# Hybrid pooling and attention layer on one core: the pooling mixer's trailing sums computed on DVE

## The chip, the cores and the metric

The kernel runs on one core of a Trainium2 chip. A core has five engines with an instruction queue each: TensorE (PE, matrix products), VectorE (DVE), ScalarE (ACT), GpSimd (POOL) and SyncE (SP, which here only starts transfers). Each engine takes its own queue strictly in order, and the queues are tied together by semaphores: an instruction that waits for one holds up everything behind it on its engine. The metric is the device time of one execution in microseconds, as the median of several runs.

## The reference, cut to what matters

One layer of a streaming encoder works on 16 meta frames and 1024 frames of width 2048, in f32. After an RMS norm, one projection gives pooling values, pooling gates, queries, keys, values and attention gates. The pooling mixer takes, for each group of 256 channels, a trailing mean over 2, 4, 8 or 16 frames, subtracts the frame itself and applies a linear map:

```python
for gi, w in enumerate(POOL_WINDOWS):          # (2, 4, 8, 16)
    cg = cs[..., sl]                           # running sum of the frames
    lower = jnp.pad(cg, ((0, 0), (w, 0), (0, 0)))[:, :l]
    outs.append((cg - lower) / cnt - vf[..., sl])
mixed = jnp.einsum('blgc,gcd->blgd', d, pool_w)
...
mixed = concatenate([silu(pg) * pool_out, silu(ag) * attn_out])
h = h + mixed @ w_out
```

The attention is grouped-query attention over the own chunk of 64 frames, the one before it and the meta frames, with a sink per head.

## The kernel before

**Tiling.** Channels lie on the 128 partitions and frames along the free dimension. Frames are done in two halves of 512, which the code counts as h = 0 and 1; 16 meta (or carried) columns stand in front, so a pooling tile has 528 columns. In each half, the projection runs first over keys and values, then over eight query tiles, then over four groups g = 0 to 3. A last stage multiplies the mixed rows of both halves by `w_out` in seven products of half size, in two passes.

**Precision.** PE multiplies in a reduced format (fp32r), so each operand is split into a high part, rounded by ACT, and a low part, the difference, made by DVE: `raw` gives `wh` and `wl`. Each product takes three matmuls, high by high, high by low and low by high.

**A group.** It has 24 weight blocks, four to a tile: two attention gates (blocks 0 to 7), two pooling value tiles (8 to 15, jj = 0 and 1), two pooling gates (16 to 23). Between the blocks, PE does the attention of four units u (four chunks of two heads each): scores behind block 4u + 3, transposes of the probabilities behind block 4u + 8, products with the values behind block 4u + 10. After block 23 it maps the pooled values with `pool_w`, which needs both tiles' pooled values in high and low parts.

**The order of the work.** ACT and DVE have a table of places for each group, written out by hand: `todo[s]` lists what is done at place s, behind the split of weight block s + 3. On DVE there stand for unit u the row maxima (place 4u + 4), the normalised probabilities (`normalise`, 4u + 6, its last tile is `pnm`), the low parts of the transposed probabilities (`p_low`, 4u + 9, tiles `pt` and `pm`) and the unit's gated output (`o_out`, 4u + 11, tiles `o_part`, `scr`, `mixed`). The transposes of unit u on PE wait for `normalise` of u and for `p_low` and `o_out` of u - 1; the value products wait for `p_low` of u.

**The pooling values.** ACT copies a finished tile from PSUM into `pv[jj]` at places 12 and 16 (`pv_out`). POOL, told by the semaphore `s_pve`, keeps the last 16 columns (`pv_last`, first half only), scales the tile by the row factors `rb` (L567), and adds it to itself shifted by 1, 2, 4, 8 columns (L575), g + 1 times in group g, so that a window of 2, 4, 8 or 16 frames results. The last add signals `s_sum`. DVE takes the mean minus the frame (`pooled`, L1188, places 15 and 20), ACT rounds it (`d_high`, places 16 and 21, tile `d_h`), DVE makes the low part (`d_low`, places 17 and 22).

POOL also starts the transfers that add blocks of `w_out` in device memory (`weight_sums`, tiles `wsum`), placed behind its sums; the last stage reads them.

Of the kernel before, what the change touches and what calls it, by code (L numbers as in the profile page):

```python
# [18 lines left out]
META = 16  # L19
# [3 lines left out]
COLS = META + HALF  # L23
# [11 lines left out]
GROUPS = 4  # L35
# [5 lines left out]
ONE = 1  # L41
# [47 lines left out]
def hymba_layer(nc, xcat, norm_g, w_in, w_out, pool_w, vecs, consts, out):  # L89
    f32, f32r, bf16 = mybir.dt.float32, mybir.dt.float32r, mybir.dt.bfloat16  # L90
    ACT = mybir.ActivationFunctionType
    ALU = mybir.AluOpType
# [3 lines left out]
    with ctx:  # L96
# [3 lines left out]
        def sem(name):  # L100
            return ctx.enter_context(nc.semaphore(name))
# [19 lines left out]
        def sbi(name, shape, dt=f32):  # L121
            return inner.enter_context(nc.sbuf_tensor(name, shape, dt))
# [11 lines left out]
        pv_last = sbi("pv_last", [P, PAIRS, META])  # L134
# [55 lines left out]
        rb, gate_t, r_eps = row_buf[:, 0:COLS], row_buf[:, COLS:COLS + HALF], row_buf[:, COLS:2 * COLS]  # L190
# [24 lines left out]
        pv = [scr[:, 3136:3664], scr[:, 3664:4192]]  # L215
        v_all = scr[:, 4192:5216].rearrange("p (c n) -> p c n", c=NCH)
        psum_w = [scr[:, 5216:5744], scr[:, 5744:6272]]
# [45 lines left out]
        s_rb = sem("s_rb")  # L263
# [19 lines left out]
        s_pvr = sem("s_pvr")  # L283
        s_pvl = sem("s_pvl")
# [25 lines left out]
        s_pve = sem("s_pve")  # L310
        s_add = sem("s_add")
        s_sum = sem("s_sum")
        s_d = sem("s_d")
# [200 lines left out]
        @block.gpsimd  # L514
        def _(pool):
            for first in from_one:
                pool.sem_inc(first, ONE)

            pool.memset(kT[:, :], 0.0).then_inc(s_init, 1)
            pool.memset(vT[:, :], 0.0).then_inc(s_init, 1)  # L520
            pool.memset(vm[:, :, :].bitcast(f32), 0.0).then_inc(s_init, 1)
            pool.memset(pm[:, :].bitcast(f32), 0.0).then_inc(s_init, 1)
            pool.memset(pnm[:, :, :], 0.0).then_inc(s_init, 1)

            WSUMS = ((T5, "B11", False), (T5, "B12", True), (T6, T5, False), (T6, "B22", True),
                     (T4, T6, False), (T4, "B21", True), (T7, "B12", False), (T7, "B22", True))

            def weight_sums(place):  # L530
                kind, take, add = WSUMS[place // 2]
                p = place % 2
                if add:
                    pool.wait_ge(s_t[kind], 64)
                elif take in (T5, T6):
                    pool.wait_ge(s_t[take], 128)
                for i in range(2):
                    rows = slice(i * HALF, (i + 1) * HALF)
                    if take in (T5, T6):
                        src = wsum[take, p, rows, :]  # L540
                    else:
                        a, b = int(take[1]) - 1, int(take[2]) - 1
                        src = w_out[a * HK * P + i * HALF:a * HK * P + (i + 1) * HALF,
                                    (2 * p + b) * BLK:(2 * p + b + 1) * BLK]
                    if add:
                        pool.dma_start(wsum[kind, p, rows, :], src, accum_op=ALU.add).then_inc(s_t[kind], 16)
                    else:
                        pool.dma_start(wsum[kind, p, rows, :], src).then_inc(s_t[kind], 16)

            chained = 0  # L550
            for h in range(HALVES):
                for i in range(2):
                    pool.wait_ge(s_blk, ONE + h * IN_BLKS + KV_BLKS + 8 + 12 * i)
                    weight_sums(8 * h + i)
                for g in range(GROUPS):
                    for jj in range(2):

                        pool.wait_ge(s_pve, ONE + (h * GROUPS + g) * 2 + jj + 1)
                        pool.wait_ge(s_d, ONE + (h * GROUPS + g) * 2 + jj)
                        if g == 0 and jj == 0:  # L560
                            pool.wait_ge(s_rb, (2, 5)[h])
                        if h == 0:
                            pool.tensor_tensor(pv_last[:, g * 2 + jj, :], pv[jj][:, COLS - META:COLS],
                                               rb[:, COLS - META:COLS], ALU.mult).then_inc(s_pvl, 1)
                            pool.wait_ge(s_pvl, g * 2 + jj + 1)
                        scaled = slice(0 if h == 0 else META, COLS)
                        pool.tensor_tensor(pv[jj][:, scaled], pv[jj][:, scaled], rb[:, scaled], ALU.mult).then_inc(s_pvr, 1)  # L567
                        pool.wait_ge(s_pvr, ONE + (h * GROUPS + g) * 2 + jj + 1)
                        src = pv[jj]
                        for lev in range(g + 1):  # L570
                            dst = psum_w[(g - lev) % 2]
                            step, lo = 2 ** lev, 2 ** (lev + 1) - 1
                            if lev:
                                pool.wait_ge(s_add, chained)
                            ins = pool.tensor_tensor(dst[:, lo:COLS], src[:, lo:COLS],  # L575
                                                     src[:, lo - step:COLS - step], ALU.add)
                            if lev < g:
                                ins.then_inc(s_add, 1)
                                chained += 1
                            else:  # L580
                                ins.then_inc(s_sum, 1)
                            src = dst
                        if g < GROUPS - 1:
                            weight_sums(8 * h + 2 + 2 * g + jj)

            for p in range(PASSES):
                one, two = slice(2 * p * BLK, (2 * p + 1) * BLK), slice((2 * p + 1) * BLK, (2 * p + 2) * BLK)
                for r in range(ROWT):
                    pool.wait_ge(s_c11, p * ROWT + r + 1)
                    pool.dma_start(out[P * r:P * (r + 1), one], c1[:, r, :]).then_inc(s_o11, 16)  # L590
                for r in range(ROWT):
                    pool.wait_ge(s_c22, p * ROWT + r + 1)
                    pool.dma_start(out[HALF + P * r:HALF + P * (r + 1), two], c22[:, r, :]).then_inc(s_o22, 16)
                    pool.wait_ge(s_c21, p * ROWT + r + 1)
                    pool.dma_start(out[HALF + P * r:HALF + P * (r + 1), one], c21[:, r, :]).then_inc(s_o21, 16)
                for r in range(ROWT if p == 0 else 0):
                    pool.wait_ge(s_c12, r + 1)
                    pool.dma_start(out[P * r:P * (r + 1), two], c1[:, r, :]).then_inc(s_o12, 16)
            for stored, count in ((s_o11, PASSES), (s_o22, PASSES), (s_o21, PASSES), (s_o12, 1)):
                pool.wait_ge(stored, 16 * ROWT * count)  # L600
# [342 lines left out]
        def _(dve):  # L943
# [9 lines left out]
            def x_low(h, k):  # L953
# [3 lines left out]
                nc.vector.scalar_tensor_tensor(low, FB[h][k % len(FB[h])], vec[:, V_G + k:V_G + k + 1], high,  # L957
                                               ALU.mult, ALU.subtract).then_inc(s_xl, 1)

            dve.wait_ge(s_vec, 16)  # L960
            dve.wait_ge(s_xt, 1)
            nc.vector.tensor_tensor(meta_g, R[2][:, 0:KT * META].rearrange("p (k c) -> p k c", c=META),
# [8 lines left out]
            for h in range(HALVES):  # L971
# [135 lines left out]
                def group(g):  # L1107
                    G = h * GROUPS + g
# [72 lines left out]
                    def gate_out(n):  # L1181
                        dve.wait_ge(s_ge[n], G + 1)
                        nc.vector.scalar_tensor_tensor(gate[n], gate_t, 1.0, gate[n],
                                                       ALU.add, ALU.mult).then_inc(s_gt[n], 1)

                    def pooled(jj):
                        dve.wait_ge(s_sum, G * 2 + jj + 1)
                        nc.vector.scalar_tensor_tensor(  # L1188
                            pv[jj][:, META:COLS], psum_w[0][:, META:COLS],
                            cst[:, bass.ds(C_INVW + g, 1)], pv[jj][:, META:COLS],  # L1190
                            ALU.mult, ALU.subtract).then_inc(s_d, 1)
# [10 lines left out]
                    todo = {s: [] for s in range(G_BLKS + 1)}  # L1202
# [8 lines left out]
                    todo[5].append((gate_out, 0))  # L1211
                    todo[8].append((gate_in, 1, R[1]))
                    todo[9].append((gate_out, 1))
                    todo[15].append((pooled, 0))
                    todo[17].append((d_low, 0))
                    todo[20].append((pooled, 1))
                    todo[22].append((d_low, 1))
                    todo[20].append((gate_in, 2, R[0]))
# [14 lines left out]
                    for s in range(G_BLKS + 1):  # L1233
# [6 lines left out]
                        if s == 1 and isinstance(g, int) and g == 0:  # L1240
                            q_norm(PAIRS - 1)

                group(0)
                group(1)
                group(2)
                group(3)

# [91 lines left out]
            todo = {n: [] for n in range(OUT_BLKS)}  # L1339
# [394 lines left out]
```

## Time and profile before

| what | before |
|---|---|
| median of 3 runs | 1193.97 us (1193.66 to 1194.76) |
| profiled execution, its own time | 1194.15 us |
| its span, first to last instruction | 1192.3 us |
| PE busy | 1182.1 us (99%) |
| DVE busy | 843.5 us (71%), 1465 instructions |
| ACT busy | 612.9 us (51%) |
| POOL busy | 118.2 us (10%), 133 instructions |
| granted TensorE clock | 1.00 |

"Busy" is the time in which an engine executes instructions other than waits and branches. PE's ends are modelled, because its matmuls overlap. In the timelines below, each row has a start, a duration, an engine, a line, the tile written and the tiles read, the shapes, the count, and in square brackets the idle time ahead of it with what ended it. Some lines of the code are helpers that many callers share: L945 is every difference on DVE, L605 every copy on ACT.

### The profile page before, as it was taken

What the parts mean: (1) busy time and instruction counts of PE and PEld (TensorE: products, weight loads), DVE (VectorE), ACT (ScalarE), POOL (GpSimd) and SP (SyncE); (2) the same over time, 40 slices, a digit from 0 to 9 for tenths busy, and PEclk for the clock granted to TensorE, in tenths of its full rate; (3) what the DMA queues carried; (4) which work ended last, traced back from release to release, by engine and by line L of the source; (5) the groups of instructions that cost most, each with busy time, mean ns of one, the idle gap of its engine ahead of it and who ended that gap; (6) DMA issues with size and microseconds to landing.
All of it is one profiled execution on the core that took longest, in us unless ns stands there. A gap on an engine that the chain in (4) does not pass through costs nothing.

```text
span 1192.3 us, 17413 instructions
## 1 busy us (share of the span) xinstructions
PE 1182.1 (99%) x6026; PEld 1007.4 (84%) x6026; DVE 843.5 (71%) x1465; ACT 612.9 (51%) x1400; POOL 118.2 (10%) x133
## 2 busy tenths in 40 slices
PE   7999999999999999999999999999999999999998
PEld 7888898898898988888888888888888888888887
DVE  4677777577586675678777586685777987756676
ACT  5744456465564665644465554654654444444442
POOL 0000011011050220000011030220400000100001
PEclk9999999999999999999999999999999999999999
DMA  7355239355477323445358263392236544553443
GB/s 242 89 159 172 79 92 228 122 185 183 126 166 188 116 81 115 126 139 168 89 121 198 80 204 114 85 231 81 79 115 220 174 142 136 176 183 122 137 150 133
DMA packets 85486, 171.27 MB, mean 144 GB/s; under 512 B 8464, under 2 KB 11792, under 8 KB 85264
## 3 DMA queue, kind: packets, MB, share of 16 engines
q1 hardware_dynamic: 72000, 129.08, 34.8%
q0 software_dynamic: 13120, 40.90, 14.1%
q8 instruction: 45, 0.74, 0.3%
q10 hardware_dynamic: 288, 0.28, 0.1%
q14 instruction: 33, 0.27, 0.1%
HBM read 157.64 MB, written 46.14 MB: 171 GB/s over the span
## 4 chain that ended last, share of the span: by engine, by line
PE 99%; DMA 0%; DVE 0%; ACT 0%; issue 0%; SPq 0%; DVEq 0%; ACTq 0%
PE R L1383 18%; PE R L1388 18%; PE R L1384 18%; PE R L1673 3%; PE R L1671 3%; PE R L1672 3%; PE OP L1673 2%; PE S L1673 2%; PE S L1671 2%; PE OP L1671 2%; PE OP L1672 2%; PE S L1672 2%; PE OP L1567 1%; PE OP L1383 1%; PE OP L1388 1%; PE OP L1384 1%
## 5 line engine op out<-in xcount | busy, mean ns | idle before, releaser
L945 DVE TENSOR_TENSOR wl<-raw,wh 128x512 fp32r<-128x512 f32 x384 | 277.9, 726 | 221.0 <-ACT wh L605 220.0
L605 ACT ACTIVATE wh<-raw 128x512 fp32r<-128x512 f32 x384 | 240.1, 629 | 363.3 <-PE R L1388 174.1
L1383 PE MATMUL R<-act_h,wh 128*128 128x512 f32 (+2 forms) x1056 | 384.5, 369 | 0.0
L1384 PE MATMUL R<-act_l,wh 128*128 128x512 f32 (+2 forms) x1056 | 378.2, 364 | 0.0
L1388 PE MATMUL R<-act_h,wl 128*128 128x512 f32 (+2 forms) x1056 | 364.8, 365 | 0.0
L1384 PEld LDWEIGHTS R<-act_l,wh 128*128 128x128 f32 x1056 | 198.8, 188 | 29.4
L1383 PEld LDWEIGHTS R<-act_h,wh 128*128 128x128 f32 x1056 | 198.4, 188 | 29.3 <-issue 0.3
L1388 PEld LDWEIGHTS R<-act_h,wl 128*128 128x128 f32 x1056 | 189.3, 188 | 32.6
L945 DVE TENSOR_TENSOR qs<-mixed,qs 64x256 fp32r<-64x256 f32 x64 | 26.9, 421 | 60.9 <-ACT qs L605 60.5
L1671 PE MATMUL R<-wh,mix_h 128*128 128x512 f32 x168 | 65.4, 389 | 0.0
L1672 PE MATMUL R<-wl,mix_h 128*128 128x512 f32 x168 | 65.4, 389 | 0.0
L1673 PE MATMUL R<-wh,mix_l 128*128 128x512 f32 x168 | 65.4, 389 | 0.0
L857 ACT ACTIVATE row_buf<-scr 128x512 f32<-128x512 f32 x32 | 20.2, 632 | 76.4 <-DVE scr L1179 76.4
L1065 DVE RECIPROCAL scr<-scr 128x512 f32<-128x512 f32 x16 | 53.6, 3348 | 0.1
L575 POOL TENSOR_TENSOR scr<-scr 128x527 f32<-128x527 f32 (+3 forms) x40 | 50.4, 1260 | 3.1
L567 POOL TENSOR_TENSOR scr<-scr,row_buf 128x528 f32<-128x528 f32 (+1 forms) x16 | 22.2, 1385 | 275.9 <-ACT scr L605 238.8
L831 ACT ACTIVATE scr<-S,nmax 128x144 f32<-128x144 f32 x128 | 47.0, 379 | 0.8
L1671 PE MATMUL S<-wh,mix_h 128*128 128x512 f32 x112 | 43.6, 389 | 0.0
L1672 PE MATMUL S<-wl,mix_h 128*128 128x512 f32 x112 | 43.6, 389 | 0.0
L1673 PE MATMUL S<-wh,mix_l 128*128 128x512 f32 x112 | 43.6, 389 | 0.0
L1671 PE MATMUL OP<-wh,mix_h 128*128 128x512 f32 x112 | 43.6, 389 | 0.0
L1672 PE MATMUL OP<-wl,mix_h 128*128 128x512 f32 x112 | 43.6, 389 | 0.0
(250 smaller groups left out, 1992.1 us busy)
## 6 DMA issues: line engine op xcount, KB each, us to landing
raw<-w_in_blocks SPq DMA_DIRECT2D x271, 256.0 KB, 2.7
wsum<-w_out_in POOLq DMA_DIRECT2D x24, 1024.0 KB, 11.6
raw<-wsum SPq DMA_DIRECT2D x64, 256.0 KB, 2.7
raw<-w_out_in SPq DMA_DIRECT2D x48, 256.0 KB, 3.2
c<-xcat SPq DMA_DIRECT2D x32, 256.0 KB, 3.6
out<-c POOLq DMA_DIRECT2D x28, 256.0 KB, 2.9
mixed<-xcat SPq DMA_DIRECT2D x10, 512.0 KB, 5.1
mx<-mixed SPq DMA_DIRECT2D x8, 512.0 KB, 3.5
```

Source lines behind the costliest of these rows:

```text
L567: pool.tensor_tensor(pv[jj][:, scaled], pv[jj][:, scaled], rb[:, scaled], ALU.mult).then_inc(s_pvr, 1)
L575: ins = pool.tensor_tensor(dst[:, lo:COLS], src[:, lo:COLS], src[:, lo - step:COLS - step], ALU.add)
L605: return nc.scalar.activation(dst, src, ACT.Copy)
L831: nc.scalar.activation(prob[:, c, :], S[:, c // 2, (c % 2) * KEYS:(c % 2 + 1) * KEYS], ACT.Exp, bias=nmax[:, c:c + 1], accum_out=den[:, c: ...
L945: return nc.vector.tensor_tensor(dst, a, b, ALU.subtract)
L1065: nc.vector.reciprocal(q_rs[t % 2], q_rs[t % 2]).then_inc(s_qrs, 1)
L1383: mm(o, wh[:, b, w], xh, start=(k == 0), stop=False)
L1384: mm(o, wh[:, b, w], xl, start=False, stop=False)
L1388: last = mm(o, wl[:, b, w], xh, start=False, stop=(k == KT - 1))
L1671: mm(banks[r], mh, wh[:, slot, :], start=(k == 0), stop=False)
L1672: mm(banks[r], mh, wl[:, slot, :], start=False, stop=False)
L1673: last = mm(banks[r], ml, wh[:, slot, :], start=False, stop=(k == HK - 1))
```

## The change

The scaling of the pooling values, the copy of the last 16 columns and the shifted adds move from POOL's queue to DVE's. They keep their shapes, their tiles and their semaphores. On DVE they become a function `window_sums(jj)`, which stands at place 14 of the group for the first tile and at place 19 for the second, at the end of what that place held. POOL waits for `s_sum` in their stead, and then starts its transfers as before.

```diff
             for h in range(HALVES):
...
                 for g in range(GROUPS):
                     for jj in range(2):
-                        pool.wait_ge(s_pve, ONE + (h * GROUPS + g) * 2 + jj + 1)
-                        pool.wait_ge(s_d, ONE + (h * GROUPS + g) * 2 + jj)
...
-                        pool.tensor_tensor(pv[jj][:, scaled], pv[jj][:, scaled], rb[:, scaled], ALU.mult).then_inc(s_pvr, 1)
...
-                            ins = pool.tensor_tensor(dst[:, lo:COLS], src[:, lo:COLS],
-                                                     src[:, lo - step:COLS - step], ALU.add)
...
+                        pool.wait_ge(s_sum, (h * GROUPS + g) * 2 + jj + 1)
                         if g < GROUPS - 1:
                             weight_sums(8 * h + 2 + 2 * g + jj)
...
+                    def window_sums(jj):
+                        nonlocal chained
+                        dve.wait_ge(s_pve, ONE + G * 2 + jj + 1)
+                        if h == 0:
+                            nc.vector.tensor_tensor(pv_last[:, g * 2 + jj, :], pv[jj][:, COLS - META:COLS],
+                                                    rb[:, COLS - META:COLS], ALU.mult).then_inc(s_pvl, 1)
+                            dve.wait_ge(s_pvl, g * 2 + jj + 1)
+                        scaled = slice(0 if h == 0 else META, COLS)
+                        nc.vector.tensor_tensor(pv[jj][:, scaled], pv[jj][:, scaled], rb[:, scaled],
+                                                ALU.mult).then_inc(s_pvr, 1)
+                        dve.wait_ge(s_pvr, ONE + G * 2 + jj + 1)
+                        src = pv[jj]
+                        for lev in range(g + 1):
+                            dst = psum_w[(g - lev) % 2]
+                            step, lo = 2 ** lev, 2 ** (lev + 1) - 1
+                            if lev:
+                                dve.wait_ge(s_add, chained)
+                            ins = nc.vector.tensor_tensor(dst[:, lo:COLS], src[:, lo:COLS],
+                                                          src[:, lo - step:COLS - step], ALU.add)
+                            if lev < g:
+                                ins.then_inc(s_add, 1)
+                                chained += 1
+                            else:
+                                ins.then_inc(s_sum, 1)
+                            src = dst
...
+                    for jj in range(2):
+                        todo[14 if jj == 0 else 19].append((window_sums, jj))
```

The first place, on DVE, in group 3 of the second half, before: the end of unit 2's `normalise` (`pnm`), then the output of unit 1 (`o_part` to `mixed`), the pooled values (L1188), and the row maxima of unit 3. The tile `scr` is a scratch area with many parts, among them `pv` and the sums.

```order
L1146 TENSOR_TENSOR pnm<-scr,rden 128x4x16
L945 TENSOR_TENSOR wl<-raw,wh 128x512 [waits s_wh]
L1165 TENSOR_TENSOR o_part<-OP,o_part 64x512 [waits s_ol,s_gt0,s_o]
L1169 TENSOR_TENSOR scr<-OP,o_part 64x256 [waits s_oa]
L1169 TENSOR_TENSOR scr<-OP,o_part 64x256
L1173 SCALAR_TENSOR_TENSOR mixed<-scr 128x256 [waits s_oa]
L1188 SCALAR_TENSOR_TENSOR scr<-scr,cst 128x512 [waits s_sum]
```

The same place after; lines have other numbers there, L920 is the difference helper and L1190 the pooled values.

```order
L1122 TENSOR_TENSOR pnm<-scr,rden 128x4x16
L1170 TENSOR_TENSOR scr<-scr,row_buf 128x512 [waits s_pve]
L1179 TENSOR_TENSOR scr<-scr 128x527 [waits s_pvr]
L1179 TENSOR_TENSOR scr<-scr 128x525 [waits s_add]
L1179 TENSOR_TENSOR scr<-scr 128x521 [waits s_add]
L1179 TENSOR_TENSOR scr<-scr 128x513 [waits s_add]
L920 TENSOR_TENSOR wl<-raw,wh 128x512 [waits s_wh]
L1141 TENSOR_TENSOR o_part<-OP,o_part 64x512 [waits s_ol,s_gt0,s_o]
L1145 TENSOR_TENSOR scr<-OP,o_part 64x256 [waits s_oa]
L1145 TENSOR_TENSOR scr<-OP,o_part 64x256
L1149 SCALAR_TENSOR_TENSOR mixed<-scr 128x256 [waits s_oa]
L1190 SCALAR_TENSOR_TENSOR scr<-scr,cst 128x512 [waits s_sum]
```

The scaling and four adds now stand ahead of the weight split and of unit 1's output.

The second place, on DVE in the same group, before: from the end of unit 2's output to unit 3's `p_low`, with the second tile's pooled values and the gate's product (L1179) between them.

```order
L1173 SCALAR_TENSOR_TENSOR mixed<-scr 128x256 [waits s_oa]
L945 TENSOR_TENSOR wl<-raw,wh 128x512 [waits s_wh]
L1188 SCALAR_TENSOR_TENSOR scr<-scr,cst 128x512 [waits s_sum]
L1179 TENSOR_TENSOR scr<-R,row_buf 128x512 [waits s_blk]
L945 TENSOR_TENSOR wl<-raw,wh 128x512 [waits s_wh]
L945 TENSOR_TENSOR pt<-PT,pt 128x4x128 [waits s_ph]
L945 TENSOR_TENSOR pm<-OP,pm 16x128 [waits s_ph]
```

The same place after; the gate's product is L1155 there.

```order
L1149 SCALAR_TENSOR_TENSOR mixed<-scr 128x256 [waits s_oa]
L1170 TENSOR_TENSOR scr<-scr,row_buf 128x512 [waits s_pve]
L1179 TENSOR_TENSOR scr<-scr 128x527 [waits s_pvr]
L1179 TENSOR_TENSOR scr<-scr 128x525 [waits s_add]
L1179 TENSOR_TENSOR scr<-scr 128x521 [waits s_add]
L1179 TENSOR_TENSOR scr<-scr 128x513 [waits s_add]
L920 TENSOR_TENSOR wl<-raw,wh 128x512 [waits s_wh]
L1190 SCALAR_TENSOR_TENSOR scr<-scr,cst 128x512 [waits s_sum]
L1155 TENSOR_TENSOR scr<-R,row_buf 128x512 [waits s_blk]
L920 TENSOR_TENSOR wl<-raw,wh 128x512 [waits s_wh]
L920 TENSOR_TENSOR pt<-PT,pt 128x4x128 [waits s_ph]
L920 TENSOR_TENSOR pm<-OP,pm 16x128 [waits s_ph]
```

Here five instructions stand ahead of the gate's product and of unit 3's `p_low`.

## Rows read from the trace of the kernel before

**Rows 1.** The page: busy time by engine, and the chain by engine.

```profile
PE 1182.1 (99%) x6026; PEld 1007.4 (84%) x6026; DVE 843.5 (71%) x1465; ACT 612.9 (51%) x1400; POOL 118.2 (10%) x133
...
PE 99%; DMA 0%; DVE 0%; ACT 0%; issue 0%; SPq 0%; DVEq 0%; ACTq 0%
```

**Rows 2.** Busy time in one stretch: PE, PEld, DVE, ACT, POOL, clock, DMA.

```profile
853.00:882.00 29.00, 29.00 (x144) 24.34 (x143) 25.68 (x54) 16.51 (x40) 6.75 (x5) 1.00 0.31 91
```

**Rows 3.** Groups by line, POOL: busy us, mean ns of one.

```profile
L575 POOL TENSOR_TENSOR scr<-scr 128x527 f32<-128x527 f32 (+3 forms) x40 | 50.4, 1260 | 3.1
```

**Rows 4.** Groups by line and form, DVE.

```profile
L1250 DVE TENSOR_TENSOR c<-c,v 128x512 f32<-128x512 f32 x16 | 10.3, 685 | 0.0
...
L1017 DVE TENSOR_TENSOR v_meta<-R,row_buf 128x16 f32<-128x16 f32 x1 | 0.2, 164 | 0.0
```

**Rows 5.** Timeline of DVE, second half, group 3.

```profile
855.75 0.68 DVE L1165 TENSOR_TENSOR o_part<-OP,o_part 64x512 f32<-64x512 f32 x1
856.46 0.86 DVE L1169 TENSOR_TENSOR scr<-OP,o_part 64x256 f32<-64x256 f32 x2
857.36 0.43 DVE L1173 SCALAR_TENSOR_TENSOR mixed<-scr 128x256 f32<-128x256 f32 x1
...
860.62 1.27 DVE L945 TENSOR_TENSOR wl<-raw,wh 128x512 fp32r<-128x512 f32 x1 [0.40 <-ACT wh L605]
...
865.09 1.12 DVE L945 TENSOR_TENSOR wl<-raw,wh 128x512 fp32r<-128x512 f32 x1 [0.61 <-ACT wh L605]
...
869.67 0.43 DVE L1173 SCALAR_TENSOR_TENSOR mixed<-scr 128x256 f32<-128x256 f32 x1
870.02 0.69 DVE L945 TENSOR_TENSOR wl<-raw,wh 128x512 fp32r<-128x512 f32 x1
870.62 0.75 DVE L1188 SCALAR_TENSOR_TENSOR scr<-scr,cst 128x512 f32<-128x512 f32 x1
871.28 0.68 DVE L1179 TENSOR_TENSOR scr<-R,row_buf 128x512 f32<-128x512 f32 x1
...
874.84 1.19 DVE L945 TENSOR_TENSOR pm<-OP,pm 16x128 fp32r<-16x128 f32 x4 [0.34 <-ACT pm L605]
```

**Rows 6.** Timeline of ACT, the same group.

```profile
858.48 0.63 ACT L605 ACTIVATE d_h<-scr 128x512 fp32r<-128x512 f32 x1 [1.31 <-DVE scr L1188]
859.95 0.63 ACT L605 ACTIVATE wh<-raw 128x512 fp32r<-128x512 f32 x1 [0.84 <-PE R L1388]
...
864.42 0.64 ACT L605 ACTIVATE wh<-raw 128x512 fp32r<-128x512 f32 x1
```

**Rows 7.** Timeline of PE, the same group: transposes (L1555), value products (L1567).

```profile
859.42 0.60 PE L1555 MATMUL PT<-cst,scr 128*128 128x128 f32 x4
...
871.64 0.60 PE L1555 MATMUL PT<-cst,scr 128*128 128x128 f32 x4
...
877.68 0.64 PE L1567 MATMUL OP<-pt,v_s 128*128 128x256 f32 x4
```

**Rows 8.** Timelines of DVE and PE, first half, group 3.

```profile
424.26 0.43 DVE L1173 SCALAR_TENSOR_TENSOR mixed<-scr 128x256 f32<-128x256 f32 x1
426.78 0.60 PE L1555 MATMUL PT<-cst,scr 128*128 128x128 f32 x4
442.08 1.18 DVE L945 TENSOR_TENSOR pm<-OP,pm 16x128 fp32r<-16x128 f32 x4 [0.34 <-ACT pm L605]
445.49 0.64 PE L1567 MATMUL OP<-pt,v_s 128*128 128x256 f32 x4
```

**Rows 9.** Timeline of POOL, second half, group 3, first tile.

```profile
843.37 1.29 POOL L567 TENSOR_TENSOR scr<-scr,row_buf 128x512 f32<-128x512 f32 x1 [54.80 <-ACT scr L605]
844.74 5.56 POOL L575 TENSOR_TENSOR scr<-scr 128x527 f32<-128x527 f32 x4
```

**Rows 10.** Instructions that write PT in the transposes: count, minimum, median, maximum ns.

```profile
L1555 PEld LDWEIGHTS PT<-cst,scr x128: 137/141/143, 162.3 to 871.9; 128*128 128x128 f32 x128
```

**Rows 11.** Waits of DVE: total us, times, longest.

```profile
DVE qs L945 <- ACT qs L605: 60.5, 32, 2.4
```

More of the change, by code:

```diff
@@ L548, in weight_sums @@
                         pool.dma_start(wsum[kind, p, rows, :], src).then_inc(s_t[kind], 16)
-            chained = 0
             for h in range(HALVES):
@@ L556, in _ @@
                     for jj in range(2):
-                        pool.wait_ge(s_pve, ONE + (h * GROUPS + g) * 2 + jj + 1)
-                        pool.wait_ge(s_d, ONE + (h * GROUPS + g) * 2 + jj)
[L560 to L566, printed above, removed]
-                        pool.tensor_tensor(pv[jj][:, scaled], pv[jj][:, scaled], rb[:, scaled], ALU.mult).then_inc(s_pvr, 1)
[L568 to L574, printed above, removed]
-                            ins = pool.tensor_tensor(dst[:, lo:COLS], src[:, lo:COLS],
-                                                     src[:, lo - step:COLS - step], ALU.add)
[L577 to L582, printed above, removed]
+                        pool.wait_ge(s_sum, (h * GROUPS + g) * 2 + jj + 1)
                         if g < GROUPS - 1:
@@ L958, in x_low @@
                                                ALU.mult, ALU.subtract).then_inc(s_xl, 1)
+            chained = 0
             dve.wait_ge(s_vec, 16)
```

## Prediction

> **What bounds the kernel now.** I began with the page: its busy shares, then the chain that ended last. TensorE is busy 1182.1 us of a span of 1192.3, and the chain is 99% PE [rows 1]. So nothing that merely shortens another engine's work can show in the time; only a wait that TensorE newly has to make can, and such a wait is paid in full. A busy PE could hide small gaps, so I next read the stretches: in the last group of the second half, from 853 to 882, PE is busy 29.00 of 29.00 us at a granted clock of 1.00 (the 2.4 GHz level) while DVE is busy 25.68 [rows 2]. The reader should keep that pair in mind: PE has nothing to spare there, and DVE has 3.3 us.
>
> Then I read the timelines of DVE, ACT and PE in that same stretch, to see how long before PE needs it each DVE result is ready. This margin is the quantity that decides.
>
> - Unit 1's attention output (`o_out`) ends at 857.36 + 0.43 = 857.79 [rows 5]; PE starts unit 2's transposes, which wait for it, at 859.42 [rows 7]. Margin 1.63.
> - The low parts of unit 3's probabilities (`p_low`) end at 874.84 + 1.19 = 876.03 [rows 5]; PE starts unit 3's value products, which wait for them, at 877.68 [rows 7]. Margin 1.65.
>
> In group 3 of the first half the same pairs give 424.69 to 426.78 = 2.09, and 443.26 to 445.49 = 2.23 [rows 8]. Read in the same way, the eight groups have first margins of 2.11, 2.12, 2.09, 2.09 in the first half and 1.62, 1.63, 1.66, 1.63 in the second; second margins of 1.81, 1.82, 1.82, 2.23 and 1.83, 1.81, 1.54, 1.65. The weight blocks are split three blocks ahead, so they are not the first to be late.
>
> **The change, part by part.** *Removed from POOL:* 40 adds at 1260 ns [rows 3], 16 scalings and eight 16-column copies. In the stretch POOL has finished the first sums by 844.74 + 5.56 = 850.30 [rows 9], long before DVE asks for them behind `o_out`. They are off the path, so removing them from POOL gains nothing.
>
> *Added to DVE:* the same instructions. The trace has no f32 addition of 527 columns with all operands in SBUF on DVE; the nearest row is 685 ns for 512 columns [rows 4], and the scalar_tensor_tensor form, 0.75 us at 870.62 [rows 5], is my upper end. The lower end for a dense forecast is that same 685; half of it is what rival A needs. I take 685 in proportion to the columns, 0.70 us. The links are dependent, one waiting for the last: the output's three operations show what that costs, 855.75 to 856.46 is 0.71 for one of 0.68 [rows 5], so 0.03 over its duration: 0.73 per add, 0.72 for the 512-column scaling. What follows the last add does not depend on it, and then the pitch is shorter than the duration: 870.02 to 870.62 is 0.60 for one of 0.69 [rows 5]. For 0.70 I take 0.62. A group g of the second half so gets a lump of 0.72 + 0.73 g + 0.62 = 1.34, 2.07, 2.80, 3.53 us, twice. In the first half the 16-column copy (0.16 for that size [rows 4], 0.20 with its wait) and 528 columns make it 1.55, 2.28, 3.01, 3.74.
>
> *Where they stand:* the first lump comes behind unit 2's normalisation and ahead of `o_out` of unit 1; the second behind `o_out` of unit 2 and ahead of the gate product, `p_low` of unit 3 and the last low parts. Both stand ahead of an instruction whose margin is 1.5 to 2.2 us. This is the core of the forecast.
>
> *First wait, last group:* `o_out` ends at 857.79 + 3.53 = 861.32, PE can go at 861.36 (0.04 for the hand-over, an estimate) instead of 859.42: 1.94 us. In general, lump + 0.04 - margin: first half 0, 0.20, 0.96, 1.69; second 0, 0.48, 1.18, 1.94 (nothing where it is negative). Sum 6.45.
>
> *Second wait, last group.* ACT works in order. Its rounding of the pooled values waits for DVE already now, for 1.31 us [rows 6]; it moves from 858.48 to 862.01, and behind it the next `wh` from 859.95 to 862.54, which is 2.59 later. The exponentials follow without a gap, so the `wh` at 864.42 comes at 867.01. DVE's product of it, now at 865.09 and stretched to 1.12 by POOL [rows 5], starts at 867.69 and takes its ordinary 0.69, so unit 2's output, now ending at 870.10, ends 2.17 later. That is 0.23 more than PE's own 1.94, and leaves 1.3 of the 1.54 before PE's transposes at 871.64 [rows 5, 7]. Then comes the second lump: everything behind it is 2.17 + 3.53 = 5.70 late. The gate product (871.28) goes first, ACT's tanh and its copies of the probabilities wait for it, and `p_low` ends at 876.03 + 5.70 = 881.73. PE, itself 1.94 late, is there at 879.62, and waits until 881.77: 2.15 us. In general, lump + 0.23 + 0.04 - margin: first half 0, 0.73, 1.46, 1.78; second 0, 0.53, 1.53, 2.15. Sum 8.2.
>
> *Each wait's end:* PE has its weights loaded ahead now; after a wait the load (141 ns before such a matmul [rows 10]) is exposed, as far as I can tell. Twelve waits make 1.7, with zero as the lower end.
>
> *Freed:* while POOL runs, DVE's products of `raw` and `wh` take 1.27 and 1.12 [rows 5] where the plain shape takes 0.69. That goes. In the second place I have counted it; in the first it buys nothing, because DVE comes to a wait for ACT's query copies next (32 waits, 60.5 us, up to 2.4 each [rows 11]).
>
> *Moved transfers:* POOL's additions of weight blocks now start behind DVE's sums, some ten microseconds later than behind its own (843.37 [rows 9] against a place behind 855). They are consumed only in the output stage, and nothing is queued behind them on POOL that anyone waits for before it. Nothing.
>
> The sum: 6.45 + 8.2 + 1.7 = 16.3 us on the profiled execution's 1194.15 us (span 1192.3 and 1.85 around it), which stands 0.2 above the median of the runs, 1193.97. Forecast **1210.3 us**. A second look at it by load alone: in 853 to 882 DVE has 3.3 us free and 1.0 to gain from POOL (1.27 and 1.12 against 0.69), and is given 7.1. It lacks 2.8, so that stretch must lengthen by at least that if the work is to be kept in it; I have 4.1, because the load is not even.
>
> **The rivals.**
> *A, no change, about 1195.* DVE's time is off PE's path as the page's 71% suggests, and the sums fit into its idle time. The mechanism would have to be a DVE addition at two elements per cycle, half of 0.70: the lump of the last group would then be 5 x 0.37 = 1.85, its waits 0.3 and 0.5, and all others next to nothing, 1 us in sum. It decides once a link takes 0.37 or less. Against it stands the 685 ns for an addition with all three operands f32 in SBUF [rows 4]. What POOL's end frees does not do it either, as it lies mostly ahead of DVE's wait for ACT. The Trainium skill speaks for this rival: the GPSIMD Engine Reference, section 4.1 (Engine selection), gives elementwise work on a tile to VectorE and calls GpSimd about two times slower for two inputs. By that rule alone the move shortens the work and cannot lose time; on the price of an instruction the rows agree (1260 against 685 ns [rows 3, 4]), but a price is not a place in a queue.
> *B, lateness that is not made good, about 1220.* If ACT and DVE do not regain anything between the two lumps, each group pays both lumps less one margin: 2 x (10.6 + 9.7) - 8 x 1.8 = 26. For it: ACT waits in line for the pooled values. Against it: ACT and DVE wait for PE or each other several times in a group (0.40, 0.61 on DVE alone [rows 5]), which absorbs.
> *C, only the first wait, about 1202.* If the first wait lets DVE gain on PE enough, the second lump falls in idle time: 6.45 + 0.9. For it: DVE waits in front of the gate's successor. Against it: that wait is for ACT's tanh, which itself waits for DVE.
> *D, faster* would need PE to run its matmuls quicker; nothing here touches it.
>
> **How the numbers follow.** The forecast's case 0.65; A 0.08; B 0.12; C 0.12; D 0.03. The likeliest case's own range: with 746 ns for 685, the 48 added instructions inside the waits give 2.9 more (1213); without hand-overs, the 0.23 and exposed loads, 3.6 less (1207); with margins misread by 0.2 in a dozen places, 1205 to 1216. To leave no more than 2 in 10 outside, the range reaches to C and near B: 1202 to 1218. A change within 0.2% (2.4 us) could not be told from none. Faster 0.03, the same 0.08, slower 0.89.
>
> **What would show it.** PE's waits should list the transposes (writing PT) waiting for DVE's output, and the value products (writing OP) waiting for DVE's `pm` parts: none in either half's group 0, growing with the group, up to about 2 us. DVE's adds should take 0.70. ACT's wait in front of the rounded pooled values should grow. DVE's `wl` mean should fall to the plain 0.69. If PE's waits name `wl` instead, or are spread into the output stage, the mechanism is another; if PE shows none, rival A was right, and the margins or the price of the adds were misread.

## The result

| | before | after |
|---|---|---|
| median of 4 runs | 1194.37 us (1193.66 to 1194.77) | 1212.16 us (1211.76 to 1213.65) |
| ratio | | 1.015, 95% interval 1.0138 to 1.0162 |
| profiled execution, span | 1192.3 us | 1209.6 us |
| DVE busy | 843.5 us | 860.1 us |
| POOL busy | 118.2 us | 43.1 us |

The change costs 17.8 us; 16.3 were forecast, with a range of 1202 to 1218. The medians and ratios here and below leave out one run, of the kernel with the first tile alone on DVE, which took 1990.25 us at a granted clock of 0.559.

The page of the changed kernel, busy time and chain, answers to [rows 1]. PE's busy share fell by a point, though its work is the same; the chain that ended last is no longer PE alone, but goes through DVE and ACT.

```profile
PE 1186.3 (98%) x6026; PEld 1007.5 (83%) x6026; DVE 860.1 (71%) x1529; ACT 611.3 (51%) x1400; POOL 43.1 (4%) x69
...
PE 85%; DVE 7%; ACT 5%; issue 2%; DMA 0%; SPq 0%; ACTq 0%
```

PE's waits by releaser (total us, times, longest). L1559 are the transposes, L1571 the value products, L1149 DVE's unit output, L920 and L580 the difference and copy helpers.

```profile
PE PT L1559 <- DVE mixed L1149: 7.2, 6, 2.0
...
PE OP L1571 <- ACT pm L580: 2.9, 2, 1.6
PE OP L1571 <- DVE pm L920: 1.9, 2, 1.0
PE OP L1571 <- issue: 0.9, 2, 0.6
```

PE's timeline, the twelve instructions ahead of which it now waits; the bracket is the wait. Group 1 to 3 of the first half come first, then those of the second.

```profile
269.45 0.63 PE L1559 MATMUL PT<-cst,scr 128*128 128x128 f32 x4 [0.30 <-DVE mixed L1149]
...
288.46 0.71 PE L1571 MATMUL OP<-pt,v_s 128*128 128x256 f32 x4 [0.58 <-issue]
...
350.58 0.63 PE L1559 MATMUL PT<-cst,scr 128*128 128x128 f32 x4 [1.29 <-DVE mixed L1149]
...
370.33 0.72 PE L1571 MATMUL OP<-pt,v_s 128*128 128x256 f32 x4 [1.32 <-ACT pm L580]
...
432.95 0.63 PE L1559 MATMUL PT<-cst,scr 128*128 128x128 f32 x4 [1.78 <-DVE mixed L1149]
...
453.42 0.70 PE L1571 MATMUL OP<-pt,v_s 128*128 128x256 f32 x4 [1.57 <-ACT pm L580]
...
713.78 0.63 PE L1559 MATMUL PT<-cst,scr 128*128 128x128 f32 x4 [0.56 <-DVE mixed L1149]
...
732.56 0.71 PE L1571 MATMUL OP<-pt,v_s 128*128 128x256 f32 x4 [0.37 <-issue]
...
793.18 0.63 PE L1559 MATMUL PT<-cst,scr 128*128 128x128 f32 x4 [1.28 <-DVE mixed L1149]
...
812.66 0.74 PE L1571 MATMUL OP<-pt,v_s 128*128 128x256 f32 x4 [1.03 <-DVE pm L920]
...
874.03 1.07 PE L1559 MATMUL PT<-cst,scr 128*128 128x128 f32 x4 [2.00 <-DVE mixed L1149]
...
894.90 0.75 PE L1571 MATMUL OP<-pt,v_s 128*128 128x256 f32 x4 [0.83 <-DVE pm L920]
```

They are at the two places forecast, none in a group 0, and growing with the group, but for the last. Together they are 12.9 us. A wait costs PE more than its idle time. In the second half's group 3, unit 3's transposes and value products stand 6.04 apart before [rows 7], and 887.89 and 894.90, 7.01 apart, after, with 0.83 idle: 0.14 on top. At the other second waits it is 0.15 to 0.17, and what follows a wait comes a few hundredths later still. Over a whole group, from unit 0's transposes to those of the next group, PE loses 1.29, 3.00, 1.30 and 2.75 us in groups 1 and 2 of the two halves, where 0.88, 2.61, 0.93 and 2.31 are idle: 0.37 to 0.44 on top for two waits, some 0.2 for each. Twelve of that are 2.4.

DVE's timeline in the second half's group 3, which answers to [rows 5]. The lump runs from 867.47 to the start of the next product at 871.02, 3.55 us, and the second from 885.30 to 888.84, 3.54.

```profile
867.47 0.68 DVE L1170 TENSOR_TENSOR scr<-scr,row_buf 128x512 f32<-128x512 f32 x1
868.19 2.92 DVE L1179 TENSOR_TENSOR scr<-scr 128x527 f32<-128x527 f32 x4
871.02 0.68 DVE L920 TENSOR_TENSOR wl<-raw,wh 128x512 fp32r<-128x512 f32 x1
...
873.35 0.42 DVE L1149 SCALAR_TENSOR_TENSOR mixed<-scr 128x256 f32<-128x256 f32 x1
...
885.30 0.68 DVE L1170 TENSOR_TENSOR scr<-scr,row_buf 128x512 f32<-128x512 f32 x1
886.01 2.91 DVE L1179 TENSOR_TENSOR scr<-scr 128x527 f32<-128x527 f32 x4
888.84 0.69 DVE L920 TENSOR_TENSOR wl<-raw,wh 128x512 fp32r<-128x512 f32 x1
...
890.11 0.68 DVE L1155 TENSOR_TENSOR scr<-R,row_buf 128x512 f32<-128x512 f32 x1
...
893.66 1.19 DVE L920 TENSOR_TENSOR pm<-OP,pm 16x128 fp32r<-16x128 f32 x4 [0.34 <-ACT pm L580]
```

The unit's output ends at 873.77 and PE starts at 874.03; the `pm` parts end at 894.85 and PE starts at 894.90. Between a DVE result and the PE instruction that waits for it lies only this hand-over, 0.26 and 0.05 us.

ACT's timeline, which answers to [rows 6]. Its rounding of the pooled values now waits 4.84 us where it waited 1.31, and everything behind it in ACT's queue with it; its tanh (L832) waits for the gate product that stands behind the second lump.

```profile
874.47 0.63 ACT L580 ACTIVATE d_h<-scr 128x512 fp32r<-128x512 f32 x1 [4.84 <-DVE scr L1190]
875.01 0.61 ACT L580 ACTIVATE wh<-raw 128x512 fp32r<-128x512 f32 x1
...
890.83 0.63 ACT L832 ACTIVATE row_buf<-scr 128x512 f32<-128x512 f32 x1 [4.78 <-DVE scr L1155]
```

The last value products wait less than forecast. Why is seen in the stretches of that group (PE, PEld, DVE, ACT, POOL busy, then the granted clock):

```profile
872.00:874.00 2.00, 0.03 (x1) 0.00 (x0) 1.90 (x5) 0.00 (x0) 0.00 (x0) 1.00 0.38 130
874.00:876.00 2.00, 1.97 (x8) 1.80 (x9) 1.96 (x5) 1.53 (x3) 0.00 (x0) 0.52 0.02 5
876.00:878.00 2.00, 2.00 (x7) 1.63 (x6) 1.96 (x5) 1.87 (x7) 0.00 (x0) 0.63 0.61 143
```

After its idle 2.00 us PE runs at the 1.2 GHz level for a while: from the transposes at 874.03 to the value products at 881.69 it takes 7.66 us, where the group before takes 6.07 (793.18 to 799.25, with 1.28 idle ahead). These 1.6 us are time that DVE gains on PE, so more than half of them come off the next wait: it is 0.83 here, and 1.80 in an execution without the fall (below, *The transfers early*).

The sum against the span's 17.3 us: 12.9 idle in the twelve waits, 2.4 on top of them, 1.6 for the clock. That is 16.9. The other 0.4 arise between the first half's group 3 and the second half's group 1, where none of the twelve waits lies; they are not assigned.

### The profile page after: what moved, and what is told of

It is laid out like the page before. It is cut to its first block, busy times and chain, and to the rows that moved or that the text cites. A ratio compares the mean times of both kernels' runs of the same rounds, so it can differ in the third digit from the quotient of the medians.

```text
span 1209.6 us, 17407 instructions
## 1 busy us (share of the span) xinstructions
PE 1186.3 (98%) x6026; PEld 1007.5 (83%) x6026; DVE 860.1 (71%) x1529; ACT 611.3 (51%) x1400; POOL 43.1 (4%) x69
## 4 chain that ended last, share of the span: by engine, by line
PE 85%; DVE 7%; ACT 5%; issue 2%; DMA 0%; SPq 0%; ACTq 0%
PE R L1387 14%; PE R L1392 14%; PE R L1388 14%; PE R L1677 3%; PE R L1676 3%; PE R L1675 3%; PE OP L1677 2%; PE S L1677 2%; PE OP L1676 2%; PE S L1676 2%; PE S L1675 2%; PE OP L1675 2%; ACT pm L580 2%; DVE scr L1179 1%; DVE wl L920 1%
## 5 line engine op out<-in xcount | busy, mean ns | idle before, releaser
L920 DVE TENSOR_TENSOR wl<-raw,wh 128x512 fp32r<-128x512 f32 x384 | 263.8, 689 | 219.5 <-ACT wh L580 218.9
L580 ACT ACTIVATE wh<-raw 128x512 fp32r<-128x512 f32 x384 | 239.5, 629 | 338.3 <-PE OP L1677 164.3
L832 ACT ACTIVATE row_buf<-scr 128x512 f32<-128x512 f32 x32 | 20.2, 632 | 100.3 <-DVE scr L1155 100.3
L920 DVE TENSOR_TENSOR qs<-mixed,qs 64x256 fp32r<-64x256 f32 x64 | 26.9, 421 | 60.9 <-ACT qs L580 60.5
L1677 PE MATMUL OP<-wh,mix_l 128*128 128x512 f32 x112 | 43.6, 389 | 0.0
L920 DVE TENSOR_TENSOR pm<-OP,pm 16x128 fp32r<-16x128 f32 x128 | 36.6, 286 | 7.8 <-ACT pm L580 6.3
```

The source lines that it names most:

```text
L580: return nc.scalar.activation(dst, src, ACT.Copy)
L832: nc.scalar.activation(gate_t, gate[n], ACT.Tanh, scale=0.5).then_inc(s_ge[n], 1)
L920: return nc.vector.tensor_tensor(dst, a, b, ALU.subtract)
L1677: last = mm(banks[r], ml, wh[:, slot, :], start=False, stop=(k == HK - 1))
```

## The experiments

Three theories were set against each other. Theory 1, the forecast's: what counts is the place, two lumps ahead of results with 1.5 to 2.2 us to spare. Theory 2: what counts is the load on DVE. Theory 3: what counts is that POOL's transfers start later.

**The same work at other places.** The first tile's sums go to where DVE waits for ACT's query copies [rows 11], the second's behind the gate product.

```diff
-                        todo[14 if jj == 0 else 19].append((window_sums, jj))
...
-                    todo[20].append((pooled, 1))
+                    todo[13].insert(1, (window_sums, 0))
...
                     todo[20].append((gate_in, 2, R[0]))
+                    todo[20].append((window_sums, 1))
+                    todo[20].append((pooled, 1))
```

Expected: 

> All scalings and adds stay on DVE as in the changed kernel, but at other places: the first tile's between unit 1's p_low and unit 3's query differences (where DVE waits up to 2.4 us for ACT), the second tile's behind the gate's product, ahead of that tile's pooled values. The work on DVE is the same to the instruction. Theory 1 (the place: the lumps stand ahead of o_out of unit 1 and p_low of unit 3, whose margins are 1.5 to 2.2 us): nearly all of the 17.8 us comes back, 1194 to 1198; PE waits for DVE under 2 us in all. Theory 2 (the load: DVE has too much to do in a group's second half, wherever it stands): 1208 to 1213. Theory 3 (the transfers of weight blocks, which now start later): as now, about 1212, since they still start behind DVE's sums.

Measured: 1195.81 us, 1.001 of the kernel before (1.0001 to 1.002). DVE executes the same 1529 instructions and is busy 862.4 us, 2 more than in the changed kernel. PE's waits in the groups are all but gone:

```profile
PE R L1403 <- DMA scr<-xcat: 5.1, 1, 5.1
PE R L1445 <- DVE act_l L932: 1.0, 1, 1.0
PE OP L1445 <- DVE act_l L932: 0.4, 2, 0.3
PE OP L1571 <- DVE pm L920: 0.2, 1, 0.2
```

DVE's timeline in the second half's group 3 shows where the first lump went. The query differences (`qs`) follow it at once; DVE's wait of 2.4 us ahead of them is gone. The unit's output ends at 859.46, and PE starts its transposes at 859.82: of the lump, 2.4 us went into DVE's wait, and the margin gave the rest, from 1.63 to 0.36.

```profile
850.32 0.69 DVE L1170 TENSOR_TENSOR scr<-scr,row_buf 128x512 f32<-128x512 f32 x1
851.04 2.92 DVE L1179 TENSOR_TENSOR scr<-scr 128x527 f32<-128x527 f32 x4
853.99 0.86 DVE L920 TENSOR_TENSOR qs<-mixed,qs 64x256 fp32r<-64x256 f32 x2
...
859.04 0.42 DVE L1149 SCALAR_TENSOR_TENSOR mixed<-scr 128x256 f32<-128x256 f32 x1
```

Theory 2 wanted 1208 or more, and falls: the load is the same. Theory 3 is not settled by this run. The transfers still follow DVE's sums, but the first tile's sums now come earlier, and so does the first pair of transfers in the second half's group 0: 619.99, against 633.03 in the changed kernel. The next run tests it alone.

**The transfers early.** DVE stays as changed; POOL waits for the pooling values' copy.

```diff
-                        pool.wait_ge(s_sum, (h * GROUPS + g) * 2 + jj + 1)
+                        pool.wait_ge(s_pve, ONE + (h * GROUPS + g) * 2 + jj + 1)
```

Expected: 

> The changed kernel, but POOL starts its transfers of weight blocks when ACT has copied the pooling values (s_pve), about as early as before the change, and not behind DVE's sums. Theory 1 and 2: no change from the changed kernel, 1211 to 1213. Theory 3 (the later transfers collide with the loads of raw): back towards 1194, below 1205.

Measured: 1211.46 us, 1.0146 (1.0129 to 1.0163), as the changed kernel. POOL's first pair of transfers in the second half's group 0 starts at 620.15 instead of 633.03, and it changes nothing: theory 3 falls for the changed kernel. This run shows more: in its profiled execution the clock stays at 1.00 behind the same idle time of 2.00, and the last value products wait 1.80. PE's timeline, and DVE's, in that group:

```profile
874.20 0.63 PE L1559 MATMUL PT<-cst,scr 128*128 128x128 f32 x4 [2.00 <-DVE mixed L1149]
...
894.41 0.75 PE L1571 MATMUL OP<-pt,v_s 128*128 128x256 f32 x4 [1.80 <-DVE pm L920]
```

```profile
884.46 0.42 DVE L1149 SCALAR_TENSOR_TENSOR mixed<-scr 128x256 f32<-128x256 f32 x1
```

From these transposes to the last value products PE takes 20.21 us here (874.20 to 894.41) and 20.87 in the changed kernel (874.03 to 894.90). Of the clock's 1.6 us, 0.7 were left behind the next wait.

**One lump at a time.** The first tile alone on DVE, then the second alone; the other tile's sums are POOL's, as before the change.

```diff
+def on_dve(h, g, jj):
+    return jj == 0          # the other kernel: jj == 1
...
-                        pool.wait_ge(s_sum, (h * GROUPS + g) * 2 + jj + 1)
+                        if on_dve(h, g, jj):
+                            pool.wait_ge(s_sum, (h * GROUPS + g) * 2 + jj + 1)
+                        else:
+                            pool.wait_ge(s_pve, ONE + (h * GROUPS + g) * 2 + jj + 1)
...
-                        todo[14 if jj == 0 else 19].append((window_sums, jj))
+                        if on_dve(h, g, jj):
+                            todo[14 if jj == 0 else 19].append((window_sums, jj))
```

Expected of the first: 

> Only the first tile's scaling and adds (place 14) on DVE, the second tile's on POOL as before. Theory 1: the waits of PE's transposes stay (7.2 us in the changed kernel's trace, six of them, with some 0.15 each for the restart, and 1.6 if the clock falls once as there), those of the value products go: 1202 to 1205. Theory 2 (load, in proportion to the instructions moved): half, 1203. So the trace decides: theory 1 wants no wait of the value products.

Measured: 1202.91 us, the median of three runs, 1.0069 (1.0048 to 1.0089), 8.2 more. PE's waits (other line numbers, same instructions):

```profile
PE PT L1590 <- DVE mixed L1181: 7.0, 6, 2.0
...
PE OP L1602 <- issue: 0.6, 2, 0.4
```

The transposes' six waits are all there; the value products' are gone but for two of 0.4 and 0.2, in the second half's groups 1 and 0, which theory 1 did not want. Ahead of each, ACT waits about 2 us for the load of a weight block; in group 1:

```profile
724.68 0.63 ACT L613 ACTIVATE wh<-raw 128x512 fp32r<-128x512 f32 x1 [2.06 <-DMA raw<-w_in_blocks]
```

POOL's two pairs of transfers start 7.4 us apart there (706.77 and 714.21), in the changed kernel 15.8 (711.15 and 726.98), where ACT's wait for such a load in these groups is 0.17 at most. So a piece of theory 3 may be right in this kernel, some 0.6 us; that the transfers are the cause was not tried.

Expected of the second: 

> Only the second tile's scaling and adds (place 19) on DVE, the first tile's on POOL as before. Theory 1: the waits of the transposes of unit 2 are gone; the value products of unit 3 wait as before or somewhat less, since DVE arrives without the 0.2 us carried over from the first lump, and POOL's running first sums cost DVE little: 4 to 7 us, 1198 to 1202. The two halves then need not add up to 17.8. Theory 2: half, 1203.

Measured: 1199.48 us, 1.0044 (1.0027 to 1.006), 4.8 more, and no wait of the transposes:

```profile
PE OP L1602 <- DVE pm L953: 1.7, 2, 1.3
PE OP L1602 <- ACT pm L613: 1.5, 2, 0.9
```

The two add up to 13.0, not to 17.8. The second lump alone costs 3.2 us of idle time, and with the first, in the kernel with early transfers, 6.6 (0.58, 1.24, 1.58, 0.35, 1.06, 1.80). So the first lump leaves something behind that the second pays for; what it is stands below, with the second waits.

**The same number of instructions in large and in small lumps.** Group 3 alone on DVE, then groups 0 and 1 alone: 20 of the 56 long instructions each time.

```diff
-    return jj == 0
+    return g == 3          # the other kernel: g < 2
```

Expected of group 3: 

> Only group 3 of each half has its scalings and adds on DVE (20 of the 56 long instructions), the other groups on POOL. Theory 1 (a lump costs what it exceeds a margin of 1.5 to 2.2 us by): the four waits of group 3, 1.8 + 1.6 + 2.0 + 1.8 as in the changed kernel and 0.15 each for the restart: 7.8 us, 1202 to 1203. Theory 2 (load, in proportion to the instructions moved): 20/56 of 17.8, 6.4, 1201.

Measured: 1203.09 us, 1.007 (1.0054 to 1.0087), 8.3 more, at the upper end of theory 1's range and 1.9 more than theory 2's load would cost. PE's waits:

```profile
PE PT L1590 <- DVE mixed L1181: 3.8, 2, 2.0
PE OP L1602 <- DVE pm L953: 1.8, 1, 1.8
PE OP L1602 <- ACT pm L613: 1.6, 1, 1.6
```

Expected of groups 0 and 1: 

> Only groups 0 and 1 of each half have their scalings and adds on DVE (20 of the 56 long instructions, as many as in group 3 alone, but in lumps of 1.3 to 2.3 us), groups 2 and 3 on POOL. Theory 1: group 0 costs nothing, group 1 its four waits, 0.3 + 0.6 + 0.6 + 0.4 and 0.15 each: 2.4 us, 1196.5 to 1197.5. Theory 2: 6.4, 1201, the same as with group 3 alone.

Measured: 1197.14 us, 1.002 (1.0011 to 1.003), 2.4 more.

```profile
PE OP L1602 <- issue: 0.9, 2, 0.6
PE PT L1590 <- DVE mixed L1181: 0.8, 2, 0.6
```

The same work costs 8.3 or 2.4 us, by the size of its lumps. By load both would cost the same.

## Why the prediction was right

**The cause.** What was said of it held: PE had nothing to spare, DVE's two results had 1.5 to 2.2 us, the lumps stand ahead of them, and a lump costs what it has above the margin. Moving the lumps brings the time back; splitting the dose by group costs as the margins say.

**The lumps** were worked out as 3.53 us in the last group and measured 3.55 and 3.54. The adds take 0.69 to 0.71, by their columns, and four with what lies between them 2.92; 0.70 and 0.73 for each link were assumed. Going by the nearest row and the pitch of dependent instructions was enough.

**The first waits**: 6.45 and 0.14 each for the restart, 7.3, were forecast. Measured are 7.2 of idle time and some 0.2 each, 8.4. Idle time by group: forecast 0.20, 0.96, 1.69 and 0.48, 1.18, 1.94, measured 0.30, 1.29, 1.78 and 0.56, 1.28, 2.00. The hand-over was taken too small: PE starts 0.26 behind DVE's end (873.77 to 874.03), where 0.04 and the restart's 0.14 had been taken. The first half's group 2 has some 0.2 more than that explains; why is open. That what a restart costs is an exposed weight load was an estimate, and no run tests it; the traces show only what a wait costs PE beyond its idle time.

**The second waits**: 8.2 and 0.8 were forecast, 9.0. In the changed kernel's profiled execution they are 5.7 of idle time, in the one without the fall of the clock 6.6; with 0.2 each 6.9 and 7.8. By group, without the fall: forecast 0.73, 1.46, 1.78 and 0.53, 1.53, 2.15, measured 0.58, 1.24, 1.58 and 0.35, 1.06, 1.80. Two terms were mis-sized, and in groups 1 and 2 they offset each other.

The first is the lateness carried over: unit 2's output was to come 0.23 later against PE than before, in every group. Counted from PE's transposes of unit 2, it ends at these times (the last group's of "after" from the kernel with early transfers: 874.20 to 884.88):

| group | before | second lump alone | after |
|---|---|---|---|
| 1 and 2, both halves | 9.97 to 9.99 | 9.97 to 9.98 | 10.68 |
| 3, first half | 10.56 | 9.97 | 10.68 |
| 3, second half | 10.68 | 10.24 | 10.68 |

So in groups 1 and 2 not 0.23 but 0.7 is carried over, and in group 3 next to nothing. The middle column tells why group 3 differs. POOL does not run there in the second half of a group, and DVE is 0.6 and 0.4 earlier than before; the first lump takes 0.7 and 0.4, which is what the first lump leaves behind for the second. By what way it does so was argued (ACT's wait for the pooled values) and not tried.

The second is the lump: it was to delay all behind it by its full length. In groups 1 and 2 DVE had waited behind unit 2's output for ACT's `wh`, and the lump fills this wait. The second half's group 1, before and after:

```profile
714.22 0.43 DVE L1173 SCALAR_TENSOR_TENSOR mixed<-scr 128x256 f32<-128x256 f32 x1
715.09 0.69 DVE L945 TENSOR_TENSOR wl<-raw,wh 128x512 fp32r<-128x512 f32 x1 [0.44 <-ACT wh L605]
...
716.36 0.68 DVE L1179 TENSOR_TENSOR scr<-R,row_buf 128x512 f32<-128x512 f32 x1
```

```profile
724.03 0.43 DVE L1149 SCALAR_TENSOR_TENSOR mixed<-scr 128x256 f32<-128x256 f32 x1
...
727.72 0.68 DVE L1155 TENSOR_TENSOR scr<-R,row_buf 128x512 f32<-128x512 f32 x1
```

From the output's end to the gate product it is 1.71 before and 3.26 after: 1.55, for a lump that was forecast as 2.07. That one term came out 0.5 too small and the other as much too large is luck; the prediction had neither right in these groups. The waits fell furthest short where the terms did not offset each other: in the second half's group 2 the gate product comes 2.0 later for a lump of 2.80, since DVE's wait for `wh` had been 0.71, and in group 3 the 0.23 is missing.

**What was missing**: the fall of the clock (1.6 us, of which 0.7 remained) and the unassigned 0.4. The terms that came out too high (the second waits) and too low (the first waits, the clock) offset each other in part; the sum, 16.3 against 17.3 of the span, is better than its terms.

**The rivals.** A, no change: the instructions fit into DVE's idle time only at other places, as the first experiment shows; the price of an add was not half. B, lateness not made good (1220): no; DVE still waits for ACT in the groups, and group 0 costs PE nothing. C, the first wait alone (1202): no, the second waits are in the trace. But a smaller part of it is right, in one group: PE's own delay by the clock let DVE gain on the next wait. The moved transfers cost nothing in the changed kernel, as forecast.

## What to carry to other kernels

When one engine is busy all the time, what counts is the margin between the end of each result and the instruction there that needs it; read it from the two timelines, for every place behind the one where work is added, and pay what the added run exceeds it by. The price of the work and the busy share of the engine that takes it decide nothing by themselves: here the same instructions cost 17.8 us or about 1. Look for the place where the engine already waits, and ask what stands behind the result on the engine that consumes it, since an engine in order carries the delay to its other work.

## What the runs showed of the hardware that was not expected

- The granted clock fell to the 1.2 GHz level behind an idle time of 2.00 us of PE in the changed kernel, and did not fall behind idle times of 2.00 and 2.02 in three of the other kernels' profiled executions. What makes the difference was not tried.
- POOL's elementwise instructions had cost DVE more than the two stretched rows showed. The moved instructions take 40.7 us on DVE, by their rows, yet DVE is busy only 16.6 us longer. By the rows of the others, these became 21 us shorter when POOL no longer ran beside them, 14 of it in the weight differences (384 of them, from 726 to 689 ns in the mean); the rest of the 24 is overlap of one DVE instruction with the next. In the kernel before, where PE does not wait for DVE in the groups, this stretching cost no time.
